# Reordering the last pass of a RetNet/RWKV-7 mixer: output products, norms and router loads move within the drain

## What was changed

Output products: the first tile's slices get a seventh pause (behind the `prod` products), the second tile's first five slices go between the state steps and the norm's products. The retention norm and the previous pair's norm go from the state steps into the inverse's pauses on VectorE. The samples' head norm goes ahead of the last norm, the samples' output products ahead of the last slices, and the samples' residual, root and normed rows from the MoE phase into the drain (the last with ScalarE and GpSimd). The router's weights are loaded behind the ten early pieces. In every pass `oc` is computed ahead of the gates.

```diff
@@ top of the kernel
+        alloc(top, keep, "rw", [P, KT, NG + NE])
+        alloc(top, keep, "rb", [P, NG + NE])
@@ pe_pass
-                    if kk_ < KT - 2:
-                        w_out_part(pe, 0, [kk_])
+                    if kk_ == KT - 2:
+                        pe.wait_ge(sem("prompt_merged"), KT - 1)
+                    w_out_part(pe, 0, [kk_])
+            def second_tile(kk_):
+                if not front:
+                    w_out_part(pe, 1, [kk_])
...
                 last.then_inc(sem("prod"), 1)
+                meanwhile(0)
...
                     if c == NCH - 1:
                         last.then_inc(sem("y_mm"), 1)
+                    second_tile(c - 1)
...
+                if not front:
+                    pe.wait_ge(sem("rows_free"), KT + 1)
+                    mm(pe, M[4][:, 0:KT * B], mean64[:], sy[:].rearrange("p k b -> p (k b)"), True, True).then_inc(sem("symean"), 1)
+                    second_tile(NCH - 1)
                 past(pe, "y_copy", n)
...
             if not front:
+                second_tile(NCH)
+                pe.wait_ge(sem("sysq_ready"), 1)
+                mm(pe, M[4][:, KT * B:2 * KT * B], mean64[:], sysq[:].rearrange("p k b -> p (k b)"), True, True).then_inc(sem("syvar"), 1)
+                past(pe, "zt_copy", n)
                 past(pe, "y_sq", n)
@@ dve_pass
                 V.tensor_copy(w3, c4(M[0])).then_inc(sem("w3_ready"), 1)
                 row_sum(1)
+                if not front:
+                    norm_part(0)
...
                 V.tensor_copy(by_heads(x0[:]), heads(4, P)).then_inc(sem("x0_copy"), 1)
+                if not front:
+                    norm_part(2)
...
                 V.tensor_copy(by_heads(y1), heads(2, P)).then_inc(sem("y1_copy"), 1)
+                if not front:
+                    norm_part(1)
+                    norm_part(3)
...
-                if back:
+                if back and front:
                     norm_part(c)
...
                 V.tensor_copy(epc[:], ep[:, C - 1:TP:C])
+                done(dve, "omean_mm", i)
+                V.tensor_tensor(oc[:], os_[:], M[0][:, 0:T], sub).then_inc(sem("oc_ready"), 1)
                 done(dve, "gb_tanh", i)
...
-                done(dve, "omean_mm", i)
-                V.tensor_tensor(oc[:], os_[:], M[0][:, 0:T], sub).then_inc(sem("oc_ready"), 1)
@@ early_pieces
+            sp.dma_start(rw[:, :, 0:NG], a["router_group_w"][0].rearrange("(p k) c -> p k c", p=P)).then_inc(early[-1], 16)
+            sp.dma_start(rw[:, :, NG:NG + NE], a["router_expert_w"][0].rearrange("(p k) c -> p k c", p=P)).then_inc(early[-1], 16)
+            sp.dma_start(rb[:, 0:NG], a["router_group_b"].partition_broadcast(P)).then_inc(early[-1], 16)
+            sp.dma_start(rb[:, NG:NG + NE], a["router_expert_b"].partition_broadcast(P)).then_inc(early[-1], 16)
@@ pe_tail
-            past(pe, "yc_ready", KT)
-            w_out_part(pe, 1, range(KT - 2))
-            pe.wait_ge(sem("prompt_merged"), KT - 1)
-            for tt in range(TT):
-                w_out_part(pe, tt, [KT - 2])
+            w_out_part(pe, 1, [KT - 3])
+            w_out_part(pe, 1, [KT - 2])
+            past(pe, "zt_copy", KT)
+            pe.wait_ge(sem("merged_all"), 1)
+            w_out_samples(pe)
             pe.wait_ge(sem("prompt_merged"), KT)
             w_out_part(pe, 0, [KT - 1]).then_inc(sem("wo_mm"), 1)
             w_out_part(pe, 1, [KT - 1]).then_inc(sem("wo_mm"), 1)
-            pe.wait_ge(sem("rows_free"), KT + 1)
-            mm(pe, psum[7][:, 0:KT * B], mean64[:], sy[:].rearrange("p k b -> p (k b)"), True, True).then_inc(sem("symean"), 1)
-            pe.wait_ge(sem("sysq_ready"), 1)
-            mm(pe, psum[6][:, 0:KT * B], mean64[:], sysq[:].rearrange("p k b -> p (k b)"), True, True).then_inc(sem("syvar"), 1)
-            pe.wait_ge(sem("merged_all"), 1)
-            w_out_samples(pe)
@@ act_tail
+            for at, tt in enumerate((2, 0, 1)):
+                m = slice(0, SIZE[tt])
+                act.wait_ge(sem("x1_ready"), at + 1)
+                A.activation(junk[m, :], keep["x"][m, tt, :], ACT.Square, accum_out=stat[m, tt, 0:1]).then_inc(sem("x1_sq"), 1)
+                act.wait_ge(sem("x1_sq"), at + 1)
+                A.activation(stat[m, tt, 1:2], stat[m, tt, 0:1], ACT.Sqrt, scale=1.0 / D, bias=eps[m, 2:3]).then_inc(sem("x1_root"), 1)
+                if tt == 2:
+                    act.wait_ge(sem("x1_inv"), 1)
+                    A.activation(scaled[m, :], keep["x"][m, tt, :], ACT.Copy, scale=stat[m, tt, 2:3]).then_inc(sem("xs_scaled"), 1)
@@ dve_tail, behind the samples' norm and merged_all
+            past(dve, "ycg_ready", KT)
+            y_inverse(dve, KT)
+            y_merge(dve, KT)
...
+            for c in range(4):
+                cc = slice(c * (D // 4), (c + 1) * (D // 4))
+                last = V.tensor_tensor(x[0:B, 2, cc], x[0:B, 2, cc], M[3][c * 32:c * 32 + B, 0:D // 4], add)
+            last.then_inc(sem("x1_ready"), 1)
+            def inverse_root(at, tt):
+                dve.wait_ge(sem("x1_root"), at + 1)
+                V.reciprocal(stat[0:SIZE[tt], tt, 2:3], stat[0:SIZE[tt], tt, 1:2]).then_inc(sem("x1_inv"), 1)
+            for tt in range(TT):
+                dve.wait_ge(sem("wo_mm"), tt + 1)
+                for hf in range(2):
+                    hc = slice(hf * 512, (hf + 1) * 512)
+                    last = V.tensor_tensor(x[:, tt, hc], x[:, tt, hc], OUT[tt][hf][:], add)
+                last.then_inc(sem("x1_ready"), 1)
+                if tt == 0:
+                    inverse_root(0, 2)
+            for tt in range(TT):
+                inverse_root(tt + 1, tt)
+                dve.wait_ge(sem("x1_inv"), tt + 2)
+                V.scalar_tensor_tensor(out=xn[:, tt, :].rearrange("p (k c) -> p c k", k=KT),
+                                       in0=x[:, tt, :].rearrange("p (c k) -> p c k", k=KT), scalar=stat[:, tt, 2:3],
...
+        def pool_tail(pool):
+            past(pool, "y_mm", KT)
+            nc.gpsimd.memset(keep["xn"][:, 2, :], 0.0).then_inc(sem("xn2_zero"), 1)
+            pool.wait_ge(sem("x2_in"), 48)
+            pool.wait_ge(sem("xn2_zero"), 1)
+            pool.wait_ge(sem("xs_scaled"), 1)
+            nc.gpsimd.tensor_tensor(keep["xn"][0:B, 2, :].rearrange("p (k c) -> p c k", k=KT),
+                                    scaled[0:B, :].rearrange("p (c k) -> p c k", k=KT), gbc[0:B, :].rearrange("p (c k) -> p c k", k=KT), mult)
@@ MoE phase: the loads of rw, rb and gffn go, and the samples' add, square, root, reciprocal and normed rows
-                pe.wait_ge(sem("rw_in"), 64)
+                pe.wait_ge(sem(f"early{(EARLY - 1) // QE}"), 16 * ((EARLY - 1) % QE + 1 + 4))
...
-                        pe.wait_ge(sem("xn2_ready"), 1)
```

More of the change, by code:

```diff
@@ L677, in pe_pass @@
                 by_chunk(pe, beside(2, C, C, P), lambda ps, u: a2i[ps, u, :], lambda ps, u: at2w[ps, u, 1, :], 0, 1).then_inc(sem("inverse_mm"), 1)
-                meanwhile(0)
+                meanwhile(1)
             if front:
@@ L687, in pe_pass @@
                 by_chunk(pe, beside(2, C), lambda ps, u: a4i[ps, u, :], lambda ps, u: at4w[ps, u, 1, :], 1, 0).then_inc(sem("inverse_mm"), 1)
-                meanwhile(1)
+                meanwhile(2)
             if front:
@@ L705, in pe_pass @@
                     mm(pe, M[5][:, 0:TP], mean64[:], ysq[:, 0:TP], True, True).then_inc(sem("yvar_mm"), 1)
-                meanwhile(2)
+                meanwhile(3)
             if front:
@@ L720, in pe_pass @@
                          lambda ps, u: rhs[ps, u].rearrange("p a b -> p (a b)"), 0, 1).then_inc(sem("inverse_mm"), 1)
-                meanwhile(3)
+                meanwhile(4)
             if front:
@@ L733, in pe_pass @@
                 by_chunk(pe, beside(2, P), lambda ps, u: nti[ps, u, :], lambda ps, u: x0[ps, u, :], 1, 0).then_inc(sem("inverse_mm"), 1)
-                meanwhile(4)
+                meanwhile(5)
             if front:
@@ L741, in pe_pass @@
                 by_chunk(pe, lambda ps, u: v4(M[1])[ps, u, :], lambda ps, u: n2i[ps, u, :], lambda ps, u: y1[ps, u, :]).then_inc(sem("inverse_mm"), 1)
-                meanwhile(5)
+                meanwhile(6)
             if front:
@@ L808, in pe_pass @@
                 past(pe, f"state{NCH - 1}", n)
-                nc.tensor.transpose(M[0][0:HD, 0:P], zst[NCH - 1][:], ident[:]).then_inc(sem("zt_mm"), 1)
+                nc.tensor.transpose(M[0 if front else 5][0:HD, 0:P], zst[NCH - 1][:], ident[:]).then_inc(sem("zt_mm"), 1)
+                if not front:
+                    pe.wait_ge(sem("rows_free"), KT + 1)
+                    mm(pe, M[4][:, 0:KT * B], mean64[:], sy[:].rearrange("p k b -> p (k b)"), True, True).then_inc(sem("symean"), 1)
+                    second_tile(NCH - 1)
                 past(pe, "y_copy", n)
@@ L939, in act_pass @@
                 act.wait_ge(sem("zout_free"), n)
-                A.copy(zout[:], M[0][0:HD, 0:P].rearrange("p (h c) -> p h c", h=2)).then_inc(sem("zt_copy"), 1)
```

(100 more changed lines are left out.)

18 lines of the change are left out of this document (3 added, 15 removed).

## What the kernel has to compute

```
xn = rmsnorm(x, norm_mix);  proj = [prev_row, xn] @ w_in
o_ret  = headnorm(retention(q, k, v)) * gn_w * silu(gs)            # 8 heads of 128
y      = rwkv7_recurrence(r, decay, kmod, v, -kk, kk*a)            # 16 heads of 64
o_rwkv = (headnorm(y) * lnx_w + lnx_b + bonus) * g
x = x + (gate_a*o_ret + gate_b*o_rwkv) @ w_out
h = rmsnorm(x, norm_ffn)
group = argmax(h @ router_group_w + b);  two experts of its 8 by softmax
x = x + sum over chosen experts (silu(h@w_gate) * (h@w_up)) @ w_down   # 32 experts, 1024x256 each
out = rmsnorm(x, norm_final), and the new retention, RWKV and shift states
```

## Where the time went without the edit

| | |
|---|---|
| three runs | 811.59 us (811.57 to 811.99) |
| profiled execution, its span | 809.63 us, 808.0 us |
| TensorE matmul, weight load | 717.8 us (89%), 510.5 us (63%) |
| VectorE, ScalarE, GpSimd | 387.0 us (48%), 179.4 us (22%), 102.3 us (13%) |
| moved by DMA | 177.72 MB, 220 GB/s over the span |
| drain and routing, in the trace | about 484 to 592 us |

### Profiler output for the unedited kernel

One profiled execution on the slowest core, in us unless ns is written; L12 is line 12 of the kernel. 1 busy time (PEld: TensorE's weight loads), 2 busy tenths in 40 slices (PEclk: granted clock), 3 DMA queues, 4 the chain that ended last, 5 costly groups with the idle time before them and its releaser, 6 DMA issues. The chain is left out here.

```text
span 808.0 us, 17914 instructions
## 1 busy us (share of the span) xinstructions
PE 717.8 (89%) x7087; PEld 510.5 (63%) x7087; DVE 387.0 (48%) x984; ACT 179.4 (22%) x441; POOL 102.3 (13%) x110
## 2 busy tenths in 40 slices
PE   2799999999999999999999998775599998887884
PEld 1577877878778778778788775434565545443430
DVE  3133575575585675665765753533413332221224
ACT  3131331422413413313313222011010010000003
POOL 0000041041141220410410413100000000000000
PEclk9999999999999999999999999896599999988988
DMA  9943844735735636538447249704769999999992
GB/s 261 243 128 85 219 116 135 183 92 149 180 104 145 143 104 185 129 90 218 110 129 191 87 136 363 303 0 162 317 252 419 417 419 419 417 419 419 419 400 89
DMA packets 113241, 177.72 MB, mean 220 GB/s; under 512 B 8065, under 2 KB 93403, under 8 KB 100396
## 3 DMA queue, kind: packets, MB, share of 16 engines
q1 hardware_dynamic: 108236, 166.53, 61.5%
q0 software_dynamic: 2944, 9.18, 3.6%
q10 hardware_dynamic: 2016, 1.38, 0.7%
HBM read 168.71 MB, written 8.36 MB: 219 GB/s over the span
## 5 line engine op out<-in xcount | busy, mean ns | idle before, releaser
L308 PE MATMUL banks<-xt,wall 128*128 128x264 f32 (+1 forms) x1024 | 256.4, 398 | 5.1 <-PEq L144 4.3
L308 PEld LDWEIGHTS banks<-xt,wall 128*128 128x128 f32 x1024 | 189.0, 191 | 46.9 <-issue 7.2
L1707 PE MATMUL banks<-ring,xg 128*32 128x256 f32 x1024 | 69.8, 415 | 18.9 <-DMA ring<-in_expert_w_gate_dram 18.0
L1707 PEld LDWEIGHTS banks<-ring,xg 128*32 128x32 f32 x1024 | 39.1, 119 | 49.1 <-issue 33.1
L1679 PE MATMUL banks<-G,xn 128*128 128x128 f32 x384 | 46.5, 282 | 3.0 <-DVE G L1922 3.0
L1679 PEld LDWEIGHTS banks<-G,xn 128*128 128x128 f32 x384 | 44.9, 197 | 3.3 <-issue 3.1
L1743 PE MATMUL banks<-ysb,SW 128*128 128x512 f32 (+1 forms) x84 | 39.9, 610 | 0.0
L308 PE MATMUL banks<-wall,merged 128*128 128x512 f32 (+1 forms) x128 | 36.5, 570 | 2.9 <-DVE merged L1426 2.5
L1730 PE MATMUL banks<-ring,hT 128*32 128x512 f32 x256 | 29.3, 595 | 6.2 <-ACT hT L1807 6.2
L1938 DVE TENSOR_TENSOR x<-x,banks 128x512 f32<-128x512 f32 (+1 forms) x42 | 28.7, 684 | 9.4 <-PE banks L1743 9.4
L308 PE MATMUL banks<-xt,wlast 128*128 128x264 f32 x128 | 31.9, 393 | 0.0
(11 more groups left out here) (387 smaller groups left out, 1145.3 us busy)
## 6 DMA issues: line engine op xcount, KB each, us to landing
wall<-in_w_in_dram SPq DMA_DIRECT2D x64, 512.0 KB, 4.1
ring<-in_expert_w_gate_dram SPq DMA_DIRECT2D x32, 1024.0 KB, 24.8
ring<-in_expert_w_up_dram SPq DMA_DIRECT2D x32, 1024.0 KB, 25.7
ring<-in_expert_w_down_dram SPq DMA_DIRECT2D x28, 1024.0 KB, 26.4
vbc<-scr_rows SPq DMA_DIRECT2D x16, 640.0 KB, 7.3
wlast<-in_w_in_dram SPq DMA_DIRECT2D x8, 512.0 KB, 4.0
room<-in_state_ret_dram SPq DMA_DIRECT2D x8, 512.0 KB, 5.2
out_ret_s_dram<-room POOLq DMA_DIRECT2D x8, 512.0 KB, 4.1
```

The costliest lines, as they stand in the source:

```text
L308: return nc.tensor.matmul(out, lhsT, rhs, start=start, stop=stop, skip_group_check=loose)
L1707: last = mm((GB, UB)[m][quad(i), 0:DE], xg[q % 2][:, kk, quad(i)], place(stage * QE + i)[:, kk * DE:(kk + 1) * DE], start=(kk == 0), stop= ...
```

## Expected

From about 593 us the expert-matrix stream was taken to bind the kernel, with TensorE and VectorE handing work on before. Gains of 5 (drain), 1 (`oc`) and 3.4 us (router) sum to 9.4 us: 802.4 us, range 799.5 to 805.5.

## On the chip

New time over old: 0.9852, so faster.

The changed kernel takes 799.14 us (median, 798.58 to 800.11) against 811.58 us for the kernel before on the same chip: a ratio of 0.9852, 95% interval 0.9837 to 0.9868, or 12.4 us less. The profiled execution itself took 800.11 us, with a span of 798.5 us; against the profiled one before that is 9.5 us less, so some 3 us of the timed difference lie in how single executions fall out, and not in the two traces.

What follows compares the result with a forecast made beforehand.

Steps and rivals of the forecast that it cites:

- time up to the first expert stage comes off the end in full: MoE phase: the expert-matrix stream binds from about 593 us, so whatever brings the first stage forward shortens the kernel in full.
- a gain of 5 us behind the first state step: Drain: moved products and samples' norm end TensorE earlier, the tiles' norm becomes exposed, and the phase gains 5 us.
- 1 us for `oc`: Opening of the drain: `oc` ahead of the gates shortens the 1.83 us wait, gaining 1 us more.
- TensorE's end at 535: End of TensorE's work in the drain: near 535 us of the trace instead of 547.5.
- the phase's end at 542.5: End of the drain: near 542.5 us, after some 7 us of exposed norm behind TensorE.
- The sum for TensorE from the first state step: Drain from 510.3: about 2 us state steps, 15.5 us products, 5.3 us samples and 1.7 us small ones.
- The samples' 5.3 us: Drain: TensorE's time for the samples, 5.3 us, taken from its last 5.33 us in the kernel before.
- twenty products in 19.11 us: Kernel before, behind the states: second tile's products including two slices of both tiles, read as about 0.86 us each.
- The exposed norm behind TensorE: End of the drain: the tiles' adds, squares, roots and two `xn` writes give some 7 us behind TensorE.
- The router's loads, forecast at 3.4 us: MoE phase: the 4.39 us router-bias wait goes, but copies of transposed rows hold the logits about 1 us; gain 3.4.
- the logits stay as slow as they are: MoE phase: the logits and the routing keep their slow times, so no gain was counted there.
- The way to the other side: Drain: TensorE at 1.2 GHz doubles the moved products' 17 us, exposed norm behind, giving 816 us; slower had chance 0.03.

## Review

### Why the prediction was right in its course and short in its size

**The main cause.** The drain no longer leaves TensorE waiting. From the first state step to the last output product of the drain the changed kernel needs 22.76 us instead of 37.2; TensorE idles for 0.1 us there instead of 8.6, at a granted clock of 1.00 (2.4 GHz) instead of a mean of 0.86. Two moves carry most of it, and each was undone alone. With the samples' head norm and output products put back behind the last slices the kernel took 808.88 us, 0.9995 times the kernel before (0.9976 to 1.0015), so the whole gain went: the two waits of TensorE for that norm, 1.7 and 2.6 us, were back, and the samples' rows stood behind them. With the second tile's products put back into one stretch behind the states it took 806.19 us, 0.9948 times the kernel before against 0.9852 with all of the change. In the traces, that stretch takes 29.85 us with the first move undone and 27.90 us with the second, so they are worth 7.1 and 5.1 of its 14.5 us. One slice of the first tile, two products of 0.86 us, left the stretch for the front half of the drain, the part up to the first state step. That leaves about half a microsecond for the reciprocals that left the state steps; this is an estimate that takes the moves to add up, and the reciprocals were not put back alone. The two timed losses, 9.7 and 7.1 us, add up to more than the gain of 12.4 us; in their traces, 1.8 us (the phase change of the one) and 1.7 us (the front half of the other, at a lower clock) are lost outside that stretch, and why is open.

**That time up to the first expert stage comes off the end in full: right.** From the first expert product to the end of the span it takes 219.4 us before and 219.6 after, and 218.5 to 219.9 in four variants of the two kernels, though that product starts anywhere from 578.9 to 588.6. The expert stream sets that part; what was moved ahead of it changed its length by 1.0 us at most.

**The drain, forecast at a gain of 5 us behind the first state step and 1 us for `oc`: right in the sum, by errors that cancelled.** The prediction put TensorE's end at 535 and the phase's end at 542.5; the trace has 535.27 and 542.76. That they fit so well is luck. The sum for TensorE from the first state step was 24.7 us, and it took 22.76. The samples' 5.3 us in it were read from a stretch of the kernel before with a mean clock of 0.68 (stretch, its length, busy time and count of TensorE's products, its weight loads, VectorE, ScalarE and GpSimd, then the granted clock):

```profile
542.14:547.47 5.33, 5.33 (x64) 2.19 (x64) 4.10 (x3) 0.38 (x2) 0.00 (x0) 0.68 0.00 0
```

At 2.4 GHz they took about 3.9 us (10.80 us for them and eight products of 0.86). Nor do twenty products in 19.11 us give the 0.86 us each that the prediction names, but 0.96; 0.86 us is what one takes at 2.4 GHz. The exposed norm behind TensorE took 7.49 us, as forecast. The front half of the drain, which was forecast to lose nothing, lost 1.83 us (27.95 against 26.12 us): in the timeline TensorE stood for 1.80 us with no releaser, where it had stood for 0.40 before, and waited 0.50 us for the previous pair's merged tile.

The wait that opens the drain shrank from 1.83 to 0.57 us, about what was forecast for `oc` ahead of the gates. But the drain opened 0.42 us later than before, since the second pass already began 1.74 us later. Its first transposes, in the kernel before (first fence) and after (second fence):

```profile
90.34 0.27 PE L632 MATMUL banks<-c_ident,ar 128*128 128x128 f32 x1
```

```profile
92.08 0.27 PE L640 MATMUL banks<-c_ident,ar 128*128 128x128 f32 x1
```

In three variants of the changed kernel they start at 91.37 to 91.92 us, and at 90.35 us in the kernel before with its router loads moved alone. So this delay of 1.0 to 1.7 us comes with the changed mixer in every trace of it, and takes back about what `oc` gains; the prediction has no term for it, and its cause was not tried.

**The router's loads, forecast at 3.4 us: right.** From the first transpose to the logits it takes 4.41 us instead of 7.35, and the phase change 0.2 us less: 3.2 us. Moved alone in the kernel before, they gained 0.32% (0.17 to 0.46%), 2.6 us.

**That the logits stay as slow as they are: wrong, and the step that failed.** The 32 large logit products took 4.62 us instead of 7.04. Their clock, in stretches of the kernel after (the clock is the third number from the end): the transposes, the gap, the first part of the logits, the rest.

```profile
546.85:550.50 3.65, 3.65 (x16) 3.25 (x16) 1.64 (x7) 0.59 (x1) 0.00 (x0) 0.50 0.72 251
550.50:551.26 0.76, 0.00 (x0) 0.03 (x1) 0.00 (x0) 0.71 (x2) 0.00 (x0) 1.00 0.93 367
551.26:553.60 2.34, 2.34 (x21) 2.34 (x22) 0.00 (x0) 1.16 (x1) 0.00 (x0) 1.00 1.02 427
553.60:555.90 2.30, 2.30 (x14) 2.23 (x14) 0.00 (x0) 0.00 (x0) 0.00 (x0) 0.56 1.02 427
```

TensorE stood idle for 11.6 us, did the transposes at 1.2 GHz, was granted 2.4 GHz at their end, and did about two thirds of the logits (21 of the records) in half of their time before it fell back. Before the change it had idled for only 4.3 us, came into the transposes still at 2.4 GHz, fell during them, and did all the logits at 1.2 GHz (granted clock 0.50 from 559.16 to 568.64). The shorter wait in front of the logits is not enough for this: moved into the kernel before by itself, the early router loads cut that wait to 1.13 us, and the logits still took 7.01 us. Nor is the long idle time: in the trace of the changed kernel with the loads put back it was 11.7 us, the wait 1.88 us, and the logits took 7.04. Where both were there, 11.6 to 13.0 us of idle time and a gap of 0.77 us, they took 4.62 us (the changed kernel), 4.11 (with the second tile's products put back) and 4.94 (with the samples' norm put back). So when the clock falls and rises again decides how long the logits take. Why it rose behind the transposes in these three traces and not with the loads put back, where it stayed at 0.50 through the transposes, all of the wait and the logits, stays open: one execution of each kernel was traced, and with the loads put back it was the slowest of four, by 3 us. The Trainium skill's page "TensorE: Matmul & The Clock Gate" (Part 1, What's actually happening) says that the clock follows how busy the array has been lately, between 1.2 and 2.4 GHz; these rows agree, with 0.50 and 1.00 as the levels. Part of it is given back: the gather behind the routing took 7.76 us instead of 7.09.

**The balance.** In the two traces, in us: start of the drain +0.42, its front half +1.83, from the first state step to the end of the phase -6.99, phase change -0.22, transposes and the wait for the router -2.94, logits -2.43, gather to the first expert product +0.69; together -9.65, as the first expert product shows (588.57 to 578.92). That this meets the forecast 9.4 us is again luck: TensorE's sum was 1.9 us too long and the logits, less the gather, came out 1.7 us faster than forecast, while the front half lost 1.8 us and the start of the drain came 1.4 us later than forecast. The other 2.9 us of the measured 12.4 lie between executions and stand in no trace: the traced ones took 809.63 and 800.11 us, the medians are 811.58 and 799.14. They are nearly all of what the forecast fell short by. (811.6 less the sum of 9.4 is 802.2, and not quite the 802.4 that the prediction names.)

**The way to the other side** was TensorE at 1.2 GHz through the moved products, at 816 us (its own terms, 17 us on top of 802.4, give 819). It did not come: the granted clock was 1.00 from 484.56 to 535.27, where TensorE was idle for 0.1 us behind the first state step. With the second tile's products put back behind the states, TensorE was idle for 2.6 us between the first state step and these products, and its mean clock there was 0.69.

### What to carry to other kernels

In a drain, what counts is the last wait of the engine that everything passes through: find each small chain (here a norm of eight samples) that such an engine waits for, start it earlier, and put ready work of the same engine into its pauses. Then look at what becomes exposed behind it, and at the clock of the next stage: the same products can take 4.6 or 7.0 us by what stood in front of them. A busy time read from a stretch with a low clock is too long for a sum that assumes a high one.

### What the runs showed of the hardware that was not expected

**VectorE and GpSimd held each other up.** In the kernel after, the multiplication that writes `merged` took 1.37 us; the like operation, with the same shape, took 0.43 us before. A GpSimd product ran beside it. The kernel after (first fence) and before (second fence):

```profile
505.83 0.42 DVE L1013 TENSOR_TENSOR oc<-oc,ors 128x264 f32<-128x264 f32 x1
505.97 1.40 POOL L1316 TENSOR_TENSOR prod<-st,vbc 128x512 f32<-128x512 f32 x1
506.28 1.37 DVE L1015 TENSOR_TENSOR merged<-oc,sg 128x256 f32<-128x256 f32 x1
```

```profile
512.37 0.43 DVE L985 TENSOR_TENSOR merged<-oc,sg 128x256 f32<-128x256 f32 x1
```

In all three variants of the changed kernel it took 1.37 us too, beside a GpSimd product of 1.39 to 1.40 us; the like GpSimd product took 1.26 us in the kernel before. The first of the `xn` writes took 2.70 us beside a GpSimd product of 2.35 us, the second, alone, 1.96. The Trainium skill's page "SBUF — State Buffer" (SBUF: two separate sides) says that VectorE operations with two inputs from SBUF and GpSimd operations exclude each other for a whole instruction; the first case agrees in its order, since the multiplication ended 0.28 us after the GpSimd product did.

**A standstill of TensorE without a releaser in the first tile's products.** In the kernel after (first fence) it lasted 1.80 us, in the kernel before (second fence) 0.40 us:

```profile
496.38 1.55 PE L310 MATMUL banks<-wall,merged 128*128 128x512 f32 x3 [1.80 <-issue]
```

```profile
495.13 1.12 PE L308 MATMUL banks<-wall,merged 128*128 128x512 f32 x2 [0.40 <-issue]
```

In the kernel before with the router's loads moved alone it was 0.39 us. In the changed kernel it was 2.35 us with the router's loads put back, 1.88 us with the second tile's products put back and 1.63 us with the samples' norm put back. It comes with the changed drain, and not with the router's loads; its cause was not tried. In the first two of these three traces the granted clock fell behind it, to a mean of 0.54 from 497.1 to 500.6 us and 0.52 from 495.95 to 499.4 us, and the front half of the drain took 30.11 and 29.64 us, against 27.95 and 27.77 us where the clock stayed at 1.00.
